# A streaming-encoder block: forty instead of thirty-two first keys through dense tiles

## The chip, the cores and the metric

The kernel runs on one NeuronCore of a Trainium2 chip. The metric is the device time of one execution in microseconds (us). Three runs of the kernel before took 2222.66, 2223.35 and 2226.59 us; the median is 2223.35 us. All data is float32.

The engines are TensorE (PE in the profile; its weight loads are PEld), VectorE (DVE), ScalarE (ACT), GpSimd (POOL) and SyncE (SP). The last two issue the DMAs: POOL on queue q0, SP on queue q1. All queues share the core's 16 DMA engines.

## The reference, cut to what matters

One encoder layer on 256 tokens of width 2048. A token mixer comes first; it is not touched. The second half is a layer of retrieved experts, and each expert is one neuron: a row of 2048 numbers in table U and one in table V, 8 KB each. There are 128 x 128 = 16384 experts.

```python
s_top, i_top = lax.top_k(half_scores, 16)          # per token and head: best 16 of 128 keys, twice
cand_idx = i_top[first] * 128 + i_top[second]      # 256 pairs
best, pos = lax.top_k(cand, 16)                    # best 16 pairs
gates = softmax(best)
act = einsum('td,thkd->thk', x, u_tab[idx])        # x . U row, for 8 heads x 16 choices
w = gates * gelu(act)
y = einsum('thk,thkd->td', w, v_tab[idx])          # sum of weighted V rows
```

An expert's number is 128 times its *first key* plus its second key. So 256 tokens x 8 heads x 16 choices = 32768 rows of U and as many of V are wanted. How often a first key is chosen follows from the reference's fixed inputs. Of the 32768 choices, 24122 have a first key below 96, and 22111 one below 88.

## The kernel before, in words

**Two ways to an expert.** Experts whose first key is below `FIRST_DENSE` (96 before) are gathered row by row. The other 32 first keys are *dense*. For each of them all 128 experts are one tile of 128 x 2048 numbers (1 MiB). TensorE multiplies the U tile by all 256 tokens, whether chosen or not. ScalarE takes the gelu, VectorE multiplies the result by a matrix of gates that is zero where the expert was not chosen, and TensorE multiplies that by the V tile.

**Steps.** The second half is laid out over 256 steps (n, e). n is a group of 128 tokens and one head (0 to 15: eight heads of the first 128 tokens, then eight of the others), and e is a choice (0 to 15). In a step:

- POOL issues an indirect DMA (`gather_row`, L535): U row e of group n, one row for each of 128 tokens, and V row e of group n-1. A token whose expert is dense has an index above the bound, and its row is not fetched. U rows go into a ring of five places, V rows into another of five. A gather waits until its place is free, and POOL issues in order.
- DVE multiplies the U row by the tokens and sums (`reduce_row`, L1561). The product itself is not needed, but it must be written somewhere: `products[n]`, a dead buffer (`h2`, `xr`, later the score keys' buffer `sk`).
- ACT takes the gelu of a group's 16 sums, DVE weighs them with the gates (L1572). Then PE adds the weighted V rows into PSUM (`weigh_row`, L1119), 16 steps behind the U rows.

**Dense work between them.** Tables computed at build time say what rides on which step. `DENSE_U_AT` gives the quarter tiles ("pieces") of `dense_u_piece` (L1141): 20 tiles in the 51 steps (1,13) to (4,15), and 12 in the 60 steps (5,0) to (8,11). `DENSE_V_AT` gives those of `dense_v_piece` (L1153): 32 tiles in 96 steps that end at (15,12). Dense tiles are loaded by SP (L483, L488) into two places of 1 MiB, each of which is filled again when PE has used it. Choosing the experts (DVE, `choice`) is spread over steps (0,4) to (4,15).

**Masks.** In the 64 steps (5,0) to (8,15), four tokens a step, the gates are brought into the dense layout. DVE and ACT make a column mask of each token (L1634, L779/L780), and DVE makes a row mask of a batch of 16 tokens (`mask_rows`, L1626). PE multiplies them (`spread_gates`, L1179), and DVE multiplies the product into the stored activations (`weigh_dense`, L1647; L1649 where the activation is not there yet, and `mix`, L1661, later). The ring of column masks has eight places, so DVE can be at most two steps ahead of PE here.

**Where activations lie.** `dense_act` has room for 32 tiles' activations: 16 in `arena`, 16 in `buf_a`. `sk` is in use until the scores of the query keys are done.

## Time and profile before

| | |
|---|---|
| median of three runs | 2223.35 us |
| the profiled execution | 2222.43 us, span 2220.7 us |
| PE busy | 1924.0 us (87%) |
| DVE busy | 1353.3 us (61%) |
| POOL busy | 796.8 us (36%) |
| ACT busy | 385.3 us (17%) |
| DMA moved | 722.47 MB, mean 325 GB/s |
| row sums (L1561) | 256, from 1006.4 to 2178.9 us |

The span runs from the first instruction to the last; the execution's own time is 1.7 us longer. The experts' half begins at about 1000 us. In it no engine's busy share tells the bound alone, since the mean is over stages. What each stage waits for is read from the stage.

### The profile page before, as it was taken

What the parts mean: (1) busy time and instruction counts of PE and PEld (TensorE: products, weight loads), DVE (VectorE), ACT (ScalarE), POOL (GpSimd) and SP (SyncE); (2) the same over time, 40 slices, a digit from 0 to 9 for tenths busy, and PEclk for the clock granted to TensorE, in tenths of its full rate; (3) what the DMA queues carried; (4) which work ended last, traced back from release to release, by engine and by line L of the source; (5) the groups of instructions that cost most, each with busy time, mean ns of one, the idle gap of its engine ahead of it and who ended that gap; (6) DMA issues with size and microseconds to landing.
All of it is one profiled execution on the core that took longest, in us unless ns stands there. A gap on an engine that the chain in (4) does not pass through costs nothing.

```text
span 2220.7 us, 27840 instructions
## 1 busy us (share of the span) xinstructions
PE 1924.0 (87%) x10667; PEld 1310.0 (59%) x10667; DVE 1353.3 (61%) x2003; ACT 385.3 (17%) x1010; POOL 796.8 (36%) x556
## 2 busy tenths in 40 slices
PE   4899999999999999989788788988975778778776
PEld 4788788888888888878555455555640112112221
DVE  7832377886544541157698898767865544454547
ACT  0122222211000000022132212644430000000001
POOL 1000000000000000014565545776877765656653
PEclk9999999999999999999899999888985888998987
DMA  9973456675765746429899999999999999999997
GB/s 386 423 309 114 155 232 256 264 302 221 284 255 228 278 179 256 160 70 357 329 392 416 409 412 411 405 401 403 386 405 379 405 416 414 402 406 414 400 393 284
DMA packets 104462, 722.47 MB, mean 325 GB/s; under 512 B 29949, under 2 KB 29981, under 8 KB 32045
## 3 DMA queue, kind: packets, MB, share of 16 engines
q0 software_dynamic: 78832, 465.61, 52.7%
q1 hardware_dynamic: 25522, 255.45, 28.8%
q8 instruction: 65, 1.06, 0.2%
q14 instruction: 43, 0.35, 0.0%
HBM read 858.38 MB, written 4.21 MB: 388 GB/s over the span
## 4 chain that ended last, share of the span: by engine, by line
PE 48%; DMA 31%; DVE 8%; issue 7%; POOL 3%; ACT 1%; SPq 0%; POOLq 0%; DVEq 0%
PE ps L876 24%; DMA arena<-expert_v,expert_q 14%; DMA arena<-expert_u,expert 12%; PE ps L884 10%; PE ps L900 4%; PE ps L1119 3%; POOL arena L535 3%; DMA mod_rows<-expert_v,expert_q 2%; DVE work L1561 2%; DMA mod_rows<-expert_u,expert 2%; PE ps L1153 2%; PE ps L1141 1%; PE ps L990 1%; DMA arena<-ada_early 1%; DVE buf_a L1561 1%
## 5 line engine op out<-in xcount | busy, mean ns | idle before, releaser
L1561 DVE CUSTOM_DVE_ANT_0 work<-arena,buf_b 128x2048 f32<-128x2048 f32 x166 | 380.9, 2294 | 266.9 <-DMA arena<-expert_u,expert 266.5
L876 PE MATMUL ps<-buf_a,arena 128*128 128x256 f32 x1920 | 418.5, 379 | 0.9 <-ACT arena L618 0.9
L1119 PE MATMUL ps<-arena,mod_rows 128*32 128x512 f32 x1648 | 254.1, 697 | 188.3 <-DMA arena<-expert_v,expert_q 153.0
L535 POOL DMA_INDIRECT arena<-expert_v,expert_q x206 | 351.7, 1707 | 171.0 <-PE ps L1119 106.9
L876 PEld LDWEIGHTS ps<-buf_a,arena 128*128 128x128 f32 x1920 | 363.5, 190 | 49.9 <-issue 1.2
L535 POOL DMA_INDIRECT arena<-expert_u,expert x205 | 274.7, 1340 | 180.0 <-DVE work L1561 84.4
L523 POOL DMA_DIRECT2D arena<-ada_late x32 | 16.9, 529 | 744.6 <-DVE mod_rows L1313 614.3
L1141 PE MATMUL ps<-arena 128*128 128x256 f32 x1024 | 267.9, 413 | 5.5 <-DMA arena<-dense_u 5.5
L1141 PEld LDWEIGHTS ps<-arena 128*128 128x128 f32 x1024 | 200.0, 203 | 122.2 <-issue 88.6
L1119 PEld LDWEIGHTS ps<-arena,mod_rows 128*32 128x32 f32 x1648 | 38.3, 115 | 300.5 <-DMA arena<-expert_v,expert_q 223.3
L716 ACT ACTIVATE work<-work 32x4 f32<-32x4 f32 (+3 forms) x320 | 66.4, 207 | 556.5 <-DVE work L1561 549.1
L1313 DVE SCALAR_TENSOR_TENSOR mod_rows<-arena,cols,mod_rows 128x4096 f32<-128x4096 f32 x32 | 143.4, 4481 | 13.5 <-DMA arena<-ada_late 10.4
L1153 PE MATMUL ps<-arena 128*32 128x512 f32 x1024 | 133.8, 657 | 0.0
L1561 DVE CUSTOM_DVE_ANT_0 work<-mod_rows,buf_b 128x2048 f32<-128x2048 f32 x42 | 96.4, 2294 | 57.9 <-DMA mod_rows<-expert_u,expert 57.8
L1153 PE MATMUL ps<-arena,buf_a 128*32 128x512 f32 x1024 | 131.2, 646 | 0.0
L884 PE MATMUL ps<-arena,buf_a 128*128 128x256 f32 x512 | 112.3, 379 | 0.0
L876 PE MATMUL ps<-arena 128*128 128x256 f32 x512 | 111.8, 379 | 0.0
L884 PE MATMUL ps<-arena,buf_b 128*128 128x256 f32 x512 | 111.7, 379 | 0.0
L884 PEld LDWEIGHTS ps<-arena,buf_b 128*128 128x128 f32 x512 | 97.1, 190 | 15.7 <-issue 2.8
L900 PE MATMUL ps<-buf_a,arena 128*128 128x256 f32 x384 | 94.7, 411 | 12.3 <-ACT buf_a L591 12.3
L876 PEld LDWEIGHTS ps<-arena 128*128 128x128 f32 x512 | 97.3, 190 | 13.2
L884 PEld LDWEIGHTS ps<-arena,buf_a 128*128 128x128 f32 x512 | 96.9, 190 | 13.0
(256 smaller groups left out, 2078.7 us busy)
## 6 DMA issues: line engine op xcount, KB each, us to landing
arena<-weights SPq DMA_DIRECT2D x62, 2048.0 KB, 8.5
arena<-ada_late POOLq DMA_DIRECT2D x32, 2048.0 KB, 10.4
arena<-ada_early SPq DMA_DIRECT2D x16, 2048.0 KB, 16.9
arena<-dense_u SPq DMA_DIRECT2D x32, 1024.0 KB
arena<-expert_v SPq DMA_DIRECT2D x32, 1024.0 KB
arena<-w_early SPq DMA_DIRECT2D x8, 1536.0 KB, 8.6
arena<-expert_v,expert_q POOLq DMA_INDIRECT x206, 18.3
arena<-expert_u,expert POOLq DMA_INDIRECT x205, 18.3
```

What stands on the lines that cost most here:

```text
L523: pool.dma_start(ada_slot[s], ada_late[ds((i * 2 + s) * P, P), g * ADA_COLS:(g + 1) * ADA_COLS])\
L535: pool.indirect_dma_start(slot, None, table, bass.IndirectOffsetOnAxis(ap=indices[:, n // HEADS, column:column + 1], axis=0), bounds_check ...
L716: last = run(target(k, g), source(k, g), function)
L876: last = mm(ps[:, bank, c * TOKENS:(c + 1) * TOKENS], ring[slot][:, first + k, c * P:(c + 1) * P], rhs[:, k, :], start=(k == 0), stop=(k = ...
L884: last = mm(ps[:, bank, b * COLS:(b + 1) * COLS], lhs[:, k, b * P:(b + 1) * P], ring[slot][:, k, :], start=(k == 0), stop=(k == KT - 1))
L900: last = mm(ps[:, c // 2, c % 2 * TOKENS:(c % 2 + 1) * TOKENS], early_slot[g % 2][:, k, c * P:(c + 1) * P], h_t[:, 2 * g + k, :], start=fi ...
L990: last = mm(ps[:, bank + n // 4, n % 4 * P:(n % 4 + 1) * P], decay[:, n, m], decay[:, n, m], start=True, stop=True)
L1119: last = mm(ps[j * GROUP:(j + 1) * GROUP, n // HEADS * QUADS + g, :], spread_w[n % 2][:, e, :], slot[:, j * QCOLS:(j + 1) * QCOLS], start= ...
L1141: last = mm(ps[:, 4 + a % 2, 0:TOKENS], tile[:, k, :], h2_t[:, k, :], start=k == 0, stop=k == KT - 1)
L1153: last = mm(ps[j * GROUP:(j + 1) * GROUP, r, :], dense_act[a // 16][:, a % 16, r * GROUP:(r + 1) * GROUP], dense_slot[t % 2][:, j * QCOLS: ...
L1313: v.scalar_tensor_tensor(out=sums, in0=ada_slot[s], scalar=cond[:, ds(k, 1)], in1=sums, op0=ALU.mult, op1=ALU.add).then_inc(ada_used[s], 1)
L1561: v.tensor_tensor_reduce(out=products[n], in0=u_slot[s], in1=h2[:, n // HEADS], scale=1.0, scalar=0.0, op0=ALU.mult, op1=ALU.add, accum_ou ...
```

## The change

`DENSE` becomes 40: the first keys 88 to 95 are now dense as well. That adds eight U tiles and eight V tiles, and the bound of the gathers falls from 96 to 88.

The eight new tiles' activations lie in `sk`. It is free for this because the row sums now write their product onto the U row itself. With `products` go two of DVE's waits (n = 1 and n = 3). The wait on the stored residual of the second tokens moves to n = 5, and ScalarE's wait before tile 16 is now on that store as well.

A batch of masks is 8 tokens (40 x 8 = 320 columns of PSUM) in place of 16 (32 x 16 = 512). So there are 32 batches, a row mask every two steps, and `weigh_dense` runs 32 times over three groups of tiles. 26 U tiles ride on the first 51 steps, 14 on the next 60. V tiles ride on 103 steps, from (9,6) on.

```diff
-DENSE = 32
+DENSE = 40
-BATCH = 512 // DENSE
+BATCH = 8
+        ACT_TILES = ((0, 16), (16, 32), (32, DENSE))
+        dense_act.append(sk_cols.rearrange("p (a t) -> p a t", t=TOKENS))
-        products = [h2[:, 1], xr[:, 1], xr[:, 1]] + [sk.rearrange("p c n -> p (c n)")] * (BLOCKS * HEADS - 3)
-        v_steps = row_order[10 * TOPK - 3:16 * TOPK - 3]
+        v_steps = row_order[9 * TOPK + 6:16 * TOPK - 3]
-        BEFORE_MASKS = 20
+        BEFORE_MASKS = 26
-        ACT_DELAY, MIX_DELAY = 2, 6
+        ACT_DELAY, MIX_DELAY, STEPS_OF_BATCH = 2, 3, 2
-            if step in mask_steps and mask_steps.index(step) >= MIX_DELAY and mask_steps.index(step) % 4 == MIX_DELAY % 4:
+            if step in mask_steps and mask_steps.index(step) >= MIX_DELAY and (mask_steps.index(step) - MIX_DELAY) % STEPS_OF_BATCH == 0:
                 if a == 16:
                     act_e.wait_ge(s_ex, HEADS)
-                    wait_for_row(act_e, 3 * TOPK - 1)
+                    act_e.wait_ge(s_mid[1], 16 * QUADS)
-                if n == 1 and e == 0:
+                if n == FIRST_MASKS and e == 0:
                     dve.wait_ge(s_mid[1], 16 * QUADS)
-                if n == 3 and e == 0:
-                    dve.wait_ge(s_kept, HEADS)
-                v.tensor_tensor_reduce(out=products[n], in0=u_slot[s], in1=h2[:, n // HEADS], scale=1.0, scalar=0.0,
+                v.tensor_tensor_reduce(out=u_slot[s], in0=u_slot[s], in1=h2[:, n // HEADS], scale=1.0, scalar=0.0,
-                parts = [(r, 16 * r, min(16 * r + 16, done)) for r in range(2) if done > 16 * r]
+                parts = [(r, first, min(end, done)) for r, (first, end) in enumerate(ACT_TILES) if done > first]
-                        if step % 4 == 0:
-                            mask_rows(step // 4)
+                        if step % STEPS_OF_BATCH == 0:
+                            mask_rows(step // STEPS_OF_BATCH)
```

On PE, at the first dense steps, from (1,13) on, the order before was as follows. L1119 is a V row, four matmuls of 512 columns; L1141 are a dense U tile's matmuls, four to a piece.

```order
L1119 MATMUL ps<-mod_rows 32x512 x4
L1141 MATMUL ps<-arena 128x256 x8
L1119 MATMUL ps<-arena,mod_rows 32x512 x4
L1141 MATMUL ps<-arena 128x256 x4
L1119 MATMUL ps<-arena,mod_rows 32x512 x4
L1141 MATMUL ps<-arena 128x256 x8
```

In the changed kernel the same place reads so (its lines lie two further on: L1121 is the V row, L1143 the dense tile).

```order
L1121 MATMUL ps<-mod_rows 32x512 x4
L1143 MATMUL ps<-arena 128x256 x8
L1121 MATMUL ps<-arena,mod_rows 32x512 x4
L1143 MATMUL ps<-arena 128x256 x8
L1121 MATMUL ps<-arena,mod_rows 32x512 x4
L1143 MATMUL ps<-arena 128x256 x8
```

One piece or two alternated between V rows before. Now there are two behind every V row (three behind two of the 51).

On DVE, two mask steps, late in the mask stage, before. L1561 is the row sum and its read-out, L1634 the column masks, L1626 a row mask, L1647 and L1649 the weighing of a batch.

```order
L1561 ISA work<-arena,buf_b 128x2048
L1561 ISA work 128x1
L1626 TENSOR_TENSOR mod_rows<-cst 128x512
L1634 TENSOR_SCALAR mod_rows<-cst,work 128x128 x2
L1561 ISA work<-mod_rows,buf_b 128x2048
L1561 ISA work 128x1
L1634 TENSOR_SCALAR mod_rows<-cst,work 128x128 x2
```

And two such steps in the changed kernel.

```order
L1561 ISA arena,work<-arena,buf_b 128x2048
L1561 ISA work 128x1
L1626 TENSOR_TENSOR mod_rows<-cst 128x320
L1634 TENSOR_SCALAR mod_rows<-cst,work 128x128 x2
L1561 ISA arena,work<-arena,buf_b 128x2048
L1561 ISA work 128x1
L1634 TENSOR_SCALAR mod_rows<-cst,work 128x128 x2
L1647 TENSOR_TENSOR arena<-arena,ps 128x16x8
L1647 TENSOR_TENSOR buf_a<-buf_a,ps 128x15x8
L1649 COPY buf_a<-ps 128x8
L1649 COPY work<-ps 128x8x8
```

The row sum now writes `arena` (the U row's own place). The row mask has 320 columns, and a batch is weighed every second step instead of every fourth, in four smaller instructions instead of three.

## Rows read from the trace of the kernel before

**Rows 1.** Windows: engines' busy us (instructions), granted PE clock, DMA share, GB/s.

```profile
1000.00:1137.00 137.00, 120.80 (x608) 92.12 (x606) 104.74 (x221) 26.11 (x90) 72.13 (x48) 0.95 0.91 347
1137.00:1387.00 250.00, 207.42 (x1040) 129.39 (x1040) 219.45 (x554) 64.13 (x169) 141.34 (x104) 0.96 1.01 413
1387.00:1672.00 285.00, 240.13 (x1414) 159.75 (x1414) 206.72 (x339) 134.42 (x391) 210.72 (x130) 0.88 1.00 401
1672.00:2179.00 507.00, 381.92 (x2936) 94.24 (x2936) 261.91 (x238) 19.67 (x96) 330.87 (x221) 0.85 1.00 401
2179.00:2221.00 42.00, 26.15 (x152) 7.11 (x152) 31.49 (x58) 7.06 (x27) 10.23 (x10) 0.66 0.74 272
```

**Rows 2.** DMA queues (packets, MB, share of 16 engines), whole span.

```profile
q0 software_dynamic: 78832, 465.61, 52.7%
```

**Rows 3.** DMA queues, 1137 to 1387 us.

```profile
q0 software_dynamic: 14667, 81.36, 79.7%
q1 hardware_dynamic: 2971, 21.59, 20.9%
```

**Rows 4.** DMA queues, 1387 to 1672 us.

```profile
q0 software_dynamic: 18506, 98.14, 86.2%
q1 hardware_dynamic: 2016, 15.73, 13.4%
```

**Rows 5.** DMA queues, 1672 to 2179 us.

```profile
q0 software_dynamic: 31944, 170.72, 84.1%
q1 hardware_dynamic: 4640, 31.98, 15.6%
```

**Rows 6.** Timeline of PE, U stage: start, us, what [idle before].

```profile
1161.16 1.07 PE L1119 MATMUL ps<-arena,mod_rows 128*32 128x512 f32 x8
...
1165.81 1.06 PE L1119 MATMUL ps<-mod_rows 128*32 128x512 f32 x8
...
1168.73 1.06 PE L1119 MATMUL ps<-arena,mod_rows 128*32 128x512 f32 x8
```

**Rows 7.** Waits, 1137 to 1387 us: us in total, times, longest.

```profile
PE ps L1119 <- DMA arena<-expert_v,expert_q: 23.5, 16, 2.9
PE ps L1119 <- DVE mod_rows L1572: 9.3, 3, 5.3
PE ps L1141 <- DMA arena<-dense_u: 5.5, 1, 5.5
PE ps L1119 <- DMA mod_rows<-expert_v,expert_q: 4.3, 3, 1.7
```

**Rows 8.** Timeline: SP issues the first dense tiles; PE begins.

```profile
1131.64 0.80 SPq L483 DMA_DIRECT2D arena<-dense_u  x2
...
1141.80 1.65 PE L1141 MATMUL ps<-arena 128*128 128x256 f32 x3 [5.47 <-DMA arena<-dense_u]
```

**Rows 9.** Timeline of PE, mask stage.

```profile
1600.48 1.06 PE L1119 MATMUL ps<-arena,mod_rows 128*32 128x512 f32 x8
...
1604.21 1.07 PE L1119 MATMUL ps<-arena,mod_rows 128*32 128x512 f32 x8
```

**Rows 10.** Timeline of PE, V stage.

```profile
1816.15 1.07 PE L1119 MATMUL ps<-arena,mod_rows 128*32 128x512 f32 x8 [0.97 <-DMA arena<-expert_v,expert_q]
...
1820.52 1.06 PE L1119 MATMUL ps<-arena,mod_rows 128*32 128x512 f32 x8
```

**Rows 11.** Lines of DVE: count, busy us, mean ns, idle before.

```profile
L1561 DVE CUSTOM_DVE_ANT_0 work<-arena,buf_b 128x2048 f32<-128x2048 f32 x166 | 380.9, 2294 | 266.9 <-DMA arena<-expert_u,expert 266.5
L1561 DVE CUSTOM_DVE_ANT_0 buf_b<-arena,buf_b 128x2048 f32<-128x2048 f32 x13 | 29.8, 2292 | 9.1 <-DMA arena<-expert_u,expert 8.9
L1626 DVE TENSOR_TENSOR mod_rows<-cst 128x512 f32<-128x512 f32 x16 | 11.0, 688 | 3.4 <-ACT cst L772 3.3
L1647 DVE TENSOR_TENSOR arena<-arena,ps 128x256 f32<-128x256 f32 x16 | 6.6, 413 | 3.5 <-PE ps L1179 3.5
L1647 DVE TENSOR_TENSOR buf_a<-buf_a,ps 128x128 f32<-128x128 f32 (+12 forms) x16 | 5.1, 319 | 0.0
```

More of the change, by code:

```diff
@@ L197, in block_kernel @@
         col_mask = gate1[:, 0:MASKS * N_KEYS].rearrange("p (r n) -> p r n", r=MASKS)
-        row_mask = [gate1[:, MASKS * N_KEYS + n * 512:MASKS * N_KEYS + (n + 1) * 512].rearrange("p (t a) -> p t a", t=BATCH) for n in range(2)]
+        row_mask = [gate1[:, MASKS * N_KEYS + n * 512:MASKS * N_KEYS + n * 512 + BATCH * DENSE].rearrange("p (t a) -> p t a", t=BATCH) for n in range(2)]
         ln2q = gate1[:, 0:2 * QCOLS].rearrange("p (a c) -> p a c", a=2)
@@ L269, in block_kernel @@
         at[0] = 0
-        sk = part(2048).rearrange("p (c n) -> p c n", c=2 * HEADS)
+        sk_cols = part(2048)
+        sk = sk_cols.rearrange("p (c n) -> p c n", c=2 * HEADS)
+        dense_act.append(sk_cols.rearrange("p (a t) -> p a t", t=TOKENS))
         pq_t = [part(512) for _ in range(2)]
@@ L1640, in weigh_dense @@
                 dve.wait_ge(s_gmm, (i + 1) * BATCH)
-                spread_gates = ps[:, 6 + i % 2, :].rearrange("p (t a) -> p a t", t=BATCH)
-                parts = [(r, 16 * r, min(16 * r + 16, done)) for r in range(2) if done > 16 * r]
-                parts += [(r, max(16 * r, done), 16 * r + 16) for r in range(2) if done < 16 * r + 16]
+                spread_gates = ps[:, 6 + i % 2, 0:BATCH * DENSE].rearrange("p (t a) -> p a t", t=BATCH)
+                parts = [(r, first, min(end, done)) for r, (first, end) in enumerate(ACT_TILES) if done > first]
+                parts += [(r, max(first, done), end) for r, (first, end) in enumerate(ACT_TILES) if done < end]
                 for r, first, end in parts:
```

## The prediction

> **What bounds the kernel now.** I read the page's slices first, then windows at the borders of the stages, then the DMA queues, the waits and PE's timeline of each. The experts' half starts near 1000 us. The window rows [rows 1] cut it where steps change kind: up to 1137 us the query products still run; the U stage (steps (1,13) to (4,15)) is 1137 to 1387 us, the mask stage 1387 to 1672, the V stage 1672 to 2179, the tail 2179 to 2221. In the three long stages the DMA share is 1.00 to 1.01 and they move 413, 401 and 401 GB/s. PE is busy for 207.4 of 250, 240.1 of 285 and 381.9 of 507 us, DVE for 219.5, 206.7 and 261.9. DVE's own idle time before a row sum is nearly all for the U row's DMA [rows 11]. So from 1137 to 2179 us the DMA engines are the bound, and what counts is bytes. The second thing to see is how near PE stands behind them: it pays for every dense tile.
>
> **Bytes.** A choice with a first key below the bound costs one U row and one V row of 8192 B. The reference's inputs give 24122 choices below 96: 2 x 24122 x 8192 B = 395 MB, and with the late modulation weights on the same queue (2048 x 8192 numbers, 67 MB) and some 3 MB of small loads that is the 465.6 MB of q0 [rows 2], so the count is right. Below 88 there are 22111, so 2 x 2011 x 8192 B = 32.9 MB go. Sixteen tiles of 1.049 MB come: 16.8 MB. Net 16.2 MB less. By stage, with the count of each group of steps:
> - U stage: the gathered rows fall from 9895 to 9140 (x 0.924), so q0's 81.4 MB [rows 3] become 75.2; q1's 21.6 become 27.9 with six more tiles. The sum stays at 103 MB: 0 us.
> - Mask stage: 11990 rows become 10912 (x 0.910), q0's 98.1 [rows 4] become 89.3, q1's 15.7 become 17.8 with two more tiles. 6.7 MB less at 401 GB/s: -16.8 us.
> - V stage: 21029 become 19284 (x 0.917), q0's 170.7 [rows 5] become 156.6, q1's 32.0 become 40.4 with eight. 5.8 MB less at 401: -14.4 us.
> - Before 1137 us: 339 rows, 2.8 MB, at 347 GB/s 8 us, but PE is busy for 120.8 of 137 us with query products that this doesn't shorten. Bounds 0 and -8; I take -3, nearer to PE's end.
> - Tail: its last V rows fall from 1485 to 1387, 0.8 MB or 2 us; PE and DVE work after the last row sum, with the DMA share at 0.74, so -1 (0 to -2).
>
> DMA alone: -35 us.
>
> **PE in the U stage.** This is the dear part. A V row with two pieces takes 4.65 us from start to start, with one piece 2.92 [rows 6]. Before, 80 pieces lay on 51 steps (29 with two, 22 with one): 199 us. Now 104 pieces: 49 steps with two and 2 with three (4.65 and one more piece of 1.73, 6.38): 228 + 13 = 241 us. The stage lasts 250. PE's spare time falls from about 50 to 9 us. What filled it before is 42.6 us of waits [rows 7] and 8 us by which the busy 207.4 exceed 199, at a granted clock of 0.96. Lower bound for the loss: none, if every wait is absorbed (the total is then the DMA's 250). Upper bound: 241 + 8 + 42.6 = 292 us, +42. I take that the 27.8 us of waits for V rows shrink into the spare time: such a wait exists because PE is ahead of the DMA, and a PE that is late doesn't have it. The waits at the start of a group for DVE's weights (9.3) and for the first dense tile (5.5) stay, and most of the slow clock after them: 241 + 9 + 6 + 2 = 258, +8 us.
>
> [...] The trace can't yet say how a fuller PE fares.
>
> **PE later.** A mask step with a piece takes 3.73 us [rows 9]; 56 of 64 have one now, 48 before. If all 64 had, that is 239 us, and at most a quarter of a us more on each step for gate products of 40 columns in place of 32 (16 us): PE needs 239 to 255 us of the 268 that the DMA leaves. In the V stage a V row with two pieces takes 4.37 us [rows 10]; 103 such steps would be 450 us of 493, and only 57 have two. Both fit.
>
> **DVE and ACT.** Row masks: 32 x 320 columns. 512 take 688 ns and 256 about 413 [rows 11], so 320 about 0.48: 15.4 for 11.0 us. Weighing: before 32 products (11.7 us) and 14 copies; now 81 and 43, of 128 columns or fewer. At 0.28 us each (128x256 takes 413 ns, the group of mixed sizes 319) that is 35 for 16 us. DVE gains 24 us: 207 + 24 = 231 of 268 us. It is hidden behind the DMA while DVE keeps its two steps of play; if the cover goes it costs 24. A batch is still weighed two steps behind its last token, so the bound on PE's progress is no tighter than that of the column masks, which DVE meets every step. ACT has 134 of 285. I take +2 for knocks between engines.
>
> **Row sums in place.** Writing `buf_b` takes 2292 ns and writing `work` 2294 [rows 11]. No row shows an output on its own input; bounds 0 and one more pass of 2.29 us for each of 256 (587 us). I take 0: the two output buffers in the rows don't differ by more than 2 ns, though `buf_b` also holds the second input. A U place is freed by the same instruction as before. The waits that go (n = 1, n = 3) weren't late: the DVE idles there for U rows. ScalarE's changed wait is on a store of the mixer's end, which DVE waited for at step (1,0) before; at tile 16 it is long done.
>
> **Sum.** -35 + 8 + 2 = -25 us. The profiled execution took 2222.43, so 2197.4; the median of the runs stands 0.9 us above it: 2198 us.
>
> **Rivals.**
> - *DMA all the way.* PE's waits vanish entirely and the early rows give all: -8 - 16.8 - 14.4 - 2 = -41, 2182 us. For it: PE's 241 us are still under 250. Against: 9 us of play over 51 steps.
> - *A dense tile is late.* The first tile was asked for at 1131.64 and used at 1141.80, so it takes up to 10.2 us to land [rows 8]. A place is refilled while the other is worked off: a tile's work is 2 x 4.65 - 1.0 = 8.3 us, and two tiles fit in 8.3 + 10.2, or 9.25 us each against 9.3 of PE's pace. It is just met. If tiles land in 12 us it is 10.15 each, 26 x 10.15 = 264 us, +14 in place of +8: 2204. If in 14, 11.15, 290 us, +40. [...]
> - *PE takes over and keeps its waits (slower).* Place: steps (1,13) to (4,15). PE waits for V rows; POOL issues in order, a V gather waits for a place that PE frees, and the U gather behind it waits too, so a late PE starves the DMA it then waits for. If all 42.6 us stay, the stage costs +42, and the sum is -35 + 42 + 2 = +9: 2232 us. It decides from the point where PE's stage passes 285 us (+35). For it: two pieces on every step leave no light step to catch up. Against: five places of 4.65 us hold more than one landing time.
> - *Masks in lockstep.* The mask stage keeps its 285 us because DVE, ACT and PE wait for each other at 8-token borders: the gain there goes, -25 + 17 - 2 = -10, 2213 us. Against: DVE 86% and PE 95% of 268 at most.
> - *The rows aren't fewer than counted:* q0's bytes fit the count, so 1 in 100.
>
> **How the numbers follow.** Forecast (-15 to -35) 0.64; DMA all the way 0.10; a gain of 5 to 15 (mask lockstep, or late tiles of 14 us) 0.13; no change 0.05; slower 0.08 (PE with its waits, or the in-place sum dearer than it looks). A measurement here can tell about 0.2% or 4.4 us from no change. Faster 0.87, same 0.05, slower 0.08. The range goes from 2183 to 2216: it leaves out 0.04 below and 0.13 above.
>
> **What would show it.** q0 near 432.7 MB, and q1 16.8 MB above before. The U stage between its first dense piece and (5,0) in about 258 us, PE busy over 93% of it with a clock at 0.96 or above; few waits of PE for V rows, and waits for `dense_u` under 10 us. Mask stage near 270 us, V stage near 493, both with the DMA share at 1.0. Row sums still 2.29 us. Wrong would be: a U stage above 275 us, a DMA share under 0.95 in the mask stage, waits for `dense_u` at many tiles, or row sums above 2.35 us.

## The result, and the profile after

The changed kernel takes 2212.6 us (median of five, 2209.2 to 2216.3) against 2225.3 for the kernel before on the same chip. The ratio is 0.9945, with a 95% interval of 0.9932 to 0.9959: 12.7 us faster where 25 were forecast. The direction was right and 2198 was not. The profiled execution took 2209.24 us with a span of 2207.5, 13.2 below that of before.

The windows of the kernel after, cut at the same steps as [rows 1] (columns: stretch and length, busy time of PE, PEld, DVE, ACT and POOL, granted clock, DMA share, GB/s):

```profile
1000.00:1133.00 133.00, 121.46 (x608) 92.97 (x606) 104.51 (x221) 25.65 (x88) 76.44 (x48) 0.96 0.89 334
1133.00:1382.00 249.00, 239.46 (x1208) 159.37 (x1208) 219.28 (x554) 66.98 (x178) 142.78 (x104) 0.98 1.01 410
1382.00:1665.00 283.00, 249.65 (x1506) 170.09 (x1502) 218.14 (x433) 134.93 (x394) 214.26 (x130) 0.91 0.97 381
1665.00:2166.00 501.00, 404.87 (x3452) 106.73 (x3456) 261.43 (x238) 19.75 (x97) 339.12 (x221) 0.94 0.99 396
2166.00:2207.00 41.00, 24.35 (x152) 6.09 (x144) 31.55 (x58) 7.00 (x27) 9.95 (x10) 0.71 0.73 262
```

The queues of the kernel after, beside [rows 2] (packets, MB, share of 16 engines):

```profile
q0 software_dynamic: 78832, 432.67, 49.8%
q1 hardware_dynamic: 27826, 272.22, 30.7%
```

The bytes are as forecast (432.7, and 16.8 MB more on q1). What they are worth is not. Taken between the starts of the row sums that open each stage:

| stretch | before | after | change | forecast |
|---|---|---|---|---|
| steps before (1,13) | 131.1 us | 127.2 | -3.9 | -3 |
| U stage | 249.5 | 247.9 | -1.6 | +8 |
| mask stage | 285.4 | 283.7 | -1.8 | -16.8, and +2 for knocks |
| V stage | 506.5 | 500.6 | -5.9 | -14.4 |
| tail, from the last row sum | 41.8 | 41.7 | -0.1 | -1 |

The last three columns of the window rows tell the rest. In the mask stage the DMA share fell from 1.00 to 0.97 and the rate from 401 to 381 GB/s, in the V stage from 401 to 396. Fewer bytes moved at a lower rate, for almost the same time. From the mask stage on, some other thing than bytes set part of the time. The experiments look for it.

### The profile page after: what moved, and what is told of

Same layout as the page of the kernel before. It is cut to its first block, busy times and chain, and to the rows that moved or that the text cites. A ratio compares the mean times of both kernels' runs of the same rounds, so it can differ in the third digit from the quotient of the medians.

```text
span 2207.5 us, 29556 instructions
## 1 busy us (share of the span) xinstructions
PE 1986.6 (90%) x11435; PEld 1362.3 (62%) x11435; DVE 1364.1 (62%) x2099; ACT 388.1 (18%) x1020; POOL 814.0 (37%) x556
## 3 DMA queue, kind: packets, MB, share of 16 engines
q0 software_dynamic: 78832, 432.67, 49.8%
q1 hardware_dynamic: 27826, 272.22, 30.7%
## 4 chain that ended last, share of the span: by engine, by line
PE 56%; DMA 28%; issue 6%; DVE 5%; POOL 3%; ACT 2%; SPq 0%; POOLq 0%; DVEq 0%
PE ps L878 24%; DMA arena<-expert_u,expert 15%; PE ps L886 10%; PE ps L1143 7%; DMA arena<-expert_v,expert_q 6%; DMA mod_rows<-expert_v,expert_q 4%; PE ps L1121 4%; PE ps L902 4%; POOL arena L537 2%; PE ps L1197 2%; DVE arena L1561 2%; PE ps L992 1%; DMA arena<-ada_early 1%; DMA arena<-dense_u 1%; PE ps L1181 1%
## 5 line engine op out<-in xcount | busy, mean ns | idle before, releaser
L1561 DVE CUSTOM_DVE_ANT_0 arena<-arena,buf_b 128x2048 f32<-128x2048 f32 x205 | 470.0, 2293 | 264.0 <-DMA arena<-expert_u,expert 262.8
L537 POOL DMA_INDIRECT arena<-expert_v,expert_q x206 | 332.7, 1615 | 168.3 <-PE ps L1121 79.7
L537 POOL DMA_INDIRECT arena<-expert_u,expert x205 | 308.1, 1503 | 157.9 <-DVE work L1561 55.6
L1121 PE MATMUL ps<-arena,mod_rows 128*32 128x512 f32 x1648 | 236.2, 651 | 105.2 <-DMA arena<-expert_v,expert_q 80.4
L1143 PEld LDWEIGHTS ps<-arena 128*128 128x128 f32 x1280 | 241.4, 196 | 133.0 <-issue 92.6
L1143 PE MATMUL ps<-arena 128*128 128x256 f32 x1280 | 316.2, 398 | 6.0 <-DMA arena<-dense_u 5.6
L1121 PEld LDWEIGHTS ps<-arena,mod_rows 128*32 128x32 f32 x1648 | 37.6, 112 | 210.8 <-DMA arena<-expert_v,expert_q 139.6
L1561 DVE CUSTOM_DVE_ANT_0 mod_rows<-mod_rows,buf_b 128x2048 f32<-128x2048 f32 x51 | 116.9, 2291 | 64.5 <-DMA mod_rows<-expert_u,expert 62.6
L1155 PE MATMUL ps<-arena 128*32 128x512 f32 x1024 | 122.8, 615 | 0.2 <-DMA arena<-expert_v 0.2
L1155 PE MATMUL ps<-arena,buf_a 128*32 128x512 f32 x1024 | 122.0, 611 | 1.0 <-DMA arena<-expert_v 1.0
L878 PE MATMUL ps<-arena 128*128 128x256 f32 x512 | 111.8, 379 | 0.0
L878 PEld LDWEIGHTS ps<-arena 128*128 128x128 f32 x512 | 97.3, 190 | 13.2
## 6 DMA issues: line engine op xcount, KB each, us to landing
arena<-expert_u,expert POOLq DMA_INDIRECT x205, 17.3
```

The costliest lines, as they stand in the source:

```text
L537: pool.indirect_dma_start(slot, None, table, bass.IndirectOffsetOnAxis(ap=indices[:, n // HEADS, column:column + 1], axis=0), bounds_check ...
L878: last = mm(ps[:, bank, c * TOKENS:(c + 1) * TOKENS], ring[slot][:, first + k, c * P:(c + 1) * P], rhs[:, k, :], start=(k == 0), stop=(k = ...
L1121: last = mm(ps[j * GROUP:(j + 1) * GROUP, n // HEADS * QUADS + g, :], spread_w[n % 2][:, e, :], slot[:, j * QCOLS:(j + 1) * QCOLS], start= ...
L1143: last = mm(ps[:, 4 + a % 2, 0:TOKENS], tile[:, k, :], h2_t[:, k, :], start=k == 0, stop=k == KT - 1)
L1155: last = mm(ps[j * GROUP:(j + 1) * GROUP, r, :], dense_act[a // 16][:, a % 16, r * GROUP:(r + 1) * GROUP], dense_slot[t % 2][:, j * QCOLS: ...
L1561: v.tensor_tensor_reduce(out=u_slot[s], in0=u_slot[s], in1=h2[:, n // HEADS], scale=1.0, scalar=0.0, op0=ALU.mult, op1=ALU.add, accum_out= ...
```

## The experiments

Each ratio is to the kernel before, run on the same chip; differences between two kernels are taken from their ratios, since the runs were made on several chips.

The expectations name theories by letters. A: a left-out row still costs the DMA engines a fixed time (about 90 ns). B: it costs nothing. C: TensorE is the next bound. D: the DMA engines alone are the bound, and the other engines' waits follow from them. L: the engines wait for each other at the mask borders. P: GpSimd can't issue a gather while VectorE sums a row. V: VectorE's own load is the bound. E and F are told where they come up. Where a kernel leaves work out, its expectation says which.

### Is a left-out row free?

**gathers_alone** has only gathers, 48 in each of six stretches with eight under way; the stretches differ in how many of each eight rows are fetched.

In outline:

```
for s-th gather: wait for place s of 8; indirect_dma_start(slot[s], expert_u, index[:, column], bounds_check=BOUND - 1)
```

> Only indirect gathers, nothing else: six stretches of 48 gathers of 128 rows of 8 KB, at most eight in flight. In a stretch 8, 7, 6, 5 or 4 of every 8 rows are fetched and the rest lie above the bound, spread evenly over the DMA engines; in the sixth a quarter of the rows is above the bound at random. The rest of the layer is left out. Theory A (a row above the bound still takes DMA time): a gather of 8 rows of 8 takes about 2.4 to 2.6 us in a stretch; from the stages of the two traces I work out some 300 ns of one engine for a fetched row and 90 for one above the bound, so each eighth left out saves only (300 - 90) / 1000 = 0.21 us: 2.4, 2.2, 2.0, 1.8 us for 8, 7, 6, 5 of 8. Theory B (such a row is free): 2.4, 2.1, 1.8, 1.5 us. At 4 of 8 GpSimd's own pace of 1.3 us an issue may be the bound. If uneven engines matter, the random stretch is slower than the even 6 of 8.

A gather followed the last after 2.46, 2.15, 1.83, 1.50 and 1.30 us for 8, 7, 6, 5 and 4 of 8 rows (means from the 13th gather of a stretch on). The times of 16 engines per fetched row are 308, 307, 305 and 300 ns; with 4 of 8 GpSimd itself was the limit, at 0.99 us for a gather and 0.30 between two. Three of its windows (POOL busy, clock, DMA share, GB/s), for all rows, 6 of 8 and 6 of 8 at random:

```profile
30.00:120.00 90.00, 32.14 (x33) 1.00 1.01 428
260.00:325.00 65.00, 30.56 (x31) 1.00 1.01 424
505.00:570.00 65.00, 30.31 (x31) 1.00 1.01 423
```

A left-out row is free here. Theory A falls. It falls in the kernel too: in the traces of both kernels a left-out row is a packet of 4 bytes that takes 9 ns of an engine, not 90.

**rows_back** undoes one part: the tiles stay, the rows come back.

```diff
-                                        bounds_check=GATHERED - 1, oob_is_err=False)\
+                                        bounds_check=96 * N_KEYS - 1, oob_is_err=False)\
```

> The changed kernel, but the gathers' bound stays at 96: the rows of first keys 88 to 95 are fetched as before and weighed with zero, so the output is the same. 4022 rows of 8 KB more are fetched, nothing else differs. Theory A (a row above the bound costs about 90 ns of a DMA engine against 300 for a fetched one, and DMA is the bound): 4022 x 210 ns / 16 = +53 us, 2265 us. Theory B (free rows, DMA is the bound): 4022 x 323 / 16 = +81 us, 2293 us. Theory C (the changed kernel is no longer bound by DMA but by TensorE): less, +30 us or under, since the DMA first fills its idle time.

2261.5 us, ratio 1.018 (1.0163 to 1.0197). By the ratios that is 52 us (47 to 57) more than the changed kernel for 32.9 MB, which at 401 GB/s would be 82. Theory A's number, +53, came out, but not for its reason: such a row takes 9 ns. Its mask and V stages:

```profile
1398.00:1692.00 294.00, 250.90 (x1496) 171.65 (x1494) 219.36 (x435) 135.15 (x395) 196.58 (x130) 0.92 1.00 402
1692.00:2200.00 508.00, 400.14 (x3340) 104.82 (x3344) 250.10 (x228) 19.66 (x96) 320.24 (x213) 0.93 1.00 402
```

With the same tiles, masks and matmuls, the rate is back at 402 GB/s and the share at 1.00. So the rate falls with the rows that are left out, though such a row is free by itself. What is missing is speed in fetching the remaining rows.

The queue of the kernel after, in the mask stage (1382 to 1665 us), beside [rows 4]:

```profile
q0 software_dynamic: 18366, 88.77, 80.6%
```

The share times 16 engines and the length of the stretch, over the rows, gives 328 ns per fetched row before and 337 after. By the packets of 8192 bytes alone it is 323 and 330 ns on average, with the same median, 309: some packets take longer, and the others take what they took. The engines are idle for 2 to 3% besides. The two together are the 5% from 401 to 381 GB/s.

### TensorE, the border, the masks, the side changes

**less_pe** leaves out three quarters of the matmuls of every fifth dense tile.

```diff
+                own = (a % 5 == 4)
+                if own and q < 3:
+                    return
```

(Not shown: the same return for the V tile, and the start flag of the quarter that is left.)

> The changed kernel, with three quarters of the matmuls of every fifth dense tile left out (8 U tiles and 8 V tiles; their contribution is wrong), all DMAs as before. TensorE has 8 x 3 x 1.8 us = 43 us less in the U and mask stages and about as much less in the V stage. Theory A (DMA, with its rows above the bound, is the bound, and TensorE costs only the 6.5 us at the border between the U and the mask stage): -3 to -8 us. Theory C (TensorE is the new bound in the mask and V stages): -15 us or more, towards the 2198 us that the bytes alone would give.

2210.3 us, 0.9961 (0.9946 to 0.9975): no gain over the changed kernel's 0.9945, where theory C wanted 15 us and theory A 3 to 8. Its mask stage took 287.8 us, V 494.9. The window still shows the low rate:

```profile
1384.00:1672.00 288.00, 250.78 (x1446) 165.46 (x1446) 218.98 (x435) 135.78 (x397) 216.68 (x131) 0.86 0.97 382
```

**border** moves one tile behind the border of the stages, so that no step there has three pieces (in the changed kernel 24 matmuls of 5.45 us stand before (5,0), and the first mask is 7 us late).

```diff
-        dense_steps = [row_order[TOPK + FIRST_BESIDE + 1:5 * TOPK], row_order[5 * TOPK:9 * TOPK - 4]]
+        dense_steps = [row_order[TOPK + FIRST_BESIDE + 1:5 * TOPK - 2], row_order[5 * TOPK:9 * TOPK - 4]]
-        BEFORE_MASKS = 26
+        BEFORE_MASKS = 25
```

> The changed kernel with 25 instead of 26 U tiles before the masks, on 49 instead of 51 steps: no dense piece on (4,14) and (4,15), so TensorE reaches the transposes of the choices early; 15 tiles on the 60 steps of the mask stage. In the changed kernel DVE waited 7.3 us there for TensorE and ScalarE, and GpSimd 7.0 us, and 16 steps took 6.5 us longer than before. If that wait is what the first 16 mask steps lost: -4 to -7 us. If it is hidden by the DMA's queue or comes back later: within 2 us of the changed kernel.

2213.2 us, 0.9965 (0.9953 to 0.9977): no gain. The first 16 mask steps took 72.9 us instead of 75.7, and the others gave it back: 285.2 in all.

**less_masks** cuts the column masks of all but the first eight tokens to 8 columns.

```diff
+                w = N_KEYS if t < MASKS else 8
-                v.tensor_scalar(col_mask[:, t % MASKS], keys, col_t[:, t:t + 1], gate_t[:, t:t + 1], ALU.is_equal, ALU.mult).then_inc(s_colv, 1)
+                v.tensor_scalar(col_mask[:, t % MASKS, 0:w], keys[:, 0:w], col_t[:, t:t + 1], gate_t[:, t:t + 1], ALU.is_equal, ALU.mult).then_inc(s_colv, 1)
```

(Not shown: ScalarE's two operations, with `w` columns in the same way.)

> The changed kernel with column masks of 8 instead of 128 columns from token 8 on (the gates' product is wrong); row sums, gathers, dense tiles and all waits as before. ScalarE is about 128 x 0.4 us and VectorE 128 x 0.2 us lighter in the mask stage. Theory L (lockstep of the engines over the masks keeps that stage at 284 us): the stage falls to about 270 us, -10 us or more in all. Theories P and D: within 4 us of the changed kernel.

2211.1 us, 0.994 (0.9922 to 0.9957), mask stage 284.8. Neither lockstep at the masks nor their work holds it.

**side_changes** keeps the row sums in place and the masks by 8 tokens, but has 32 dense keys again.

```diff
-DENSE = 40
+DENSE = 32
-        BEFORE_MASKS = 26
+        BEFORE_MASKS = 20
```

> The row sums in place and the masks by 8 tokens, with 32 dense first keys as before (20 tiles before the masks, V tiles on the old 96 steps): the parts of the change that move no bytes. VectorE has 24 us more in the mask stage. If they cost nothing behind the DMA: within 3 us of the kernel before, 2223. If masks by 8 tokens put the mask stage in lockstep (L): +5 us or more there.

2220.6 us, 0.9987 (0.9971 to 1.0002), mask stage 284.9 at 402 GB/s and share 1.00. The side changes cost nothing that can be told from zero. With 32 keys the rate stays at 402.

### GpSimd beside VectorE

The timeline of the kernel after shows what the earlier views hid (start, length, engine, line, operation):

```profile
1375.75 0.99 POOL L537 DMA_INDIRECT arena<-expert_u,expert  x1 [0.30 <-issue]
...
1379.38 2.29 DVE L1561 CUSTOM_DVE_ANT_0 arena<-arena,buf_b 128x2048 f32<-128x2048 f32 x1
...
1379.81 2.73 POOL L537 DMA_INDIRECT mod_rows<-expert_u,expert  x1 [0.30 <-issue]
```

The first gather begins 0.60 us before a row sum (at 1376.35) and takes 0.99 us on GpSimd. The second begins 0.43 us into a row sum, takes 2.73 and ends 0.87 us after it. Over the 157 gathers of the experts' half that begin more than 0.3 us into a row sum the length is about 3.15 us less the time that the sum has run. The kernel before has it too: half of its gathers in the mask stage took under 1.01 us, the others 2.25 on average.

**gathers_and_sums** measures it by itself: the gathers (32% left out at random) alone, beside row sums end to end, beside row sums with a 0.69 us operation between, and beside `tensor_tensor`.

```
v.tensor_tensor_reduce(out=rows[:, 0:2048], in0=rows[:, 0:2048], in1=rows[:, 2048:4096], ..., accum_out=sums)   # 128x2048 f32, 56 times
v.tensor_tensor(rows[:, 0:2048], rows[:, 0:2048], rows[:, 2048:4096], ALU.mult)                                 # 56 times
```

> Only gathers and VectorE work that has nothing to do with them; the rest of the layer is left out. Four stretches of 48 gathers with 32% of the rows above the bound at random, as in the changed kernel: alone; beside 56 row sums of 2048 columns back to back; beside 28 row sums each followed by a short tensor_scalar; beside 56 tensor_tensor multiplications of 2048 columns back to back. In the changed kernel's trace a gather that GpSimd begins x us after the start of a row sum lasts about 3.1 - x us instead of 0.99. Theory P (a row sum holds GpSimd up until it ends): alone about 1.75 us a gather, set by DMA; beside the row sums 2.3 us or more a gather, GpSimd's instruction 2 to 3 us long, DMA share far below 1. Theory D (the long instructions are only GpSimd waiting for a full DMA queue): all four stretches near 1.75 us and near 0.99 us an instruction.

The gathers' mean on GpSimd was 0.99 us alone, 2.03 beside row sums and 2.03 beside `tensor_tensor`. From gather to gather it took 1.74, 2.33 and 2.33 us, once the places were full. Windows of the four stretches (DVE, POOL busy, clock, DMA share, GB/s), the third cut off where its sums end:

```profile
20.00:85.00 65.00, 0.00 (x0) 35.59 (x36) 1.00 1.02 416
100.00:205.00 105.00, 103.44 (x91) 91.29 (x46) 1.00 0.91 305
230.00:305.00 75.00, 73.32 (x75) 67.69 (x25) 1.00 0.75 238
360.00:460.00 100.00, 98.53 (x44) 86.92 (x43) 1.00 0.91 308
```

The same gathers fall from 416 to 305 GB/s. The spacing of the gathers and the rate say the same as GpSimd's own lengths. In each of the three stretches GpSimd issued one gather for every VectorE operation of 2.29 us (46 in 105 us, 25 in 75, 43 in 100): it falls into step with them. That is why the third stretch, with a `tensor_scalar` of 128x1024 between the sums, is the worst. A sum and its `tensor_scalar` take 3.06 us together, and there is still one gather for each pair, now of 2.71 us; the break filled with that operation frees nothing. The mechanism of theory P is shown. Its size in the kernel was tried in five runs. **half_sums** sums half of each row (the output then lacks the other half's share):

```diff
-                v.tensor_tensor_reduce(out=u_slot[s], in0=u_slot[s], in1=h2[:, n // HEADS], scale=1.0, scalar=0.0,
+                v.tensor_tensor_reduce(out=u_slot[s][:, 0:1024], in0=u_slot[s][:, 0:1024], in1=h2[:, n // HEADS, 0:1024], scale=1.0, scalar=0.0,
```

> The changed kernel with row sums over the first 1024 of 2048 columns (half of each dot product is left out); gathers, dense tiles and masks as before. A row sum takes about 1.2 instead of 2.29 us. Theory P (the row sums hold up GpSimd's gathers, so the DMA runs dry at times once its work per step has shrunk to 4.2 us): -8 to -15 us, DMA idle in the mask stage near 0, gathers' mean near 1.2 us. Theory D (DMA alone bounds, its packets only became slower): within 3 us of the changed kernel. Theory L (VectorE, ScalarE and TensorE in lockstep over the masks): most of the gain in the mask stage alone, since VectorE is 70 us lighter there.

2195.3 us, 0.9877 (0.9861 to 0.9894). The mask and V stages of it:

```profile
1378.00:1660.00 282.00, 250.30 (x1523) 170.45 (x1525) 153.27 (x436) 134.61 (x392) 144.15 (x131) 0.93 0.99 391
1660.00:2150.00 490.00, 404.64 (x3444) 108.98 (x3436) 140.55 (x232) 19.66 (x96) 240.02 (x220) 0.94 1.00 401
```

GpSimd's busy time in the masks' stage falls from 214 to 144 us for as many gathers, and the V stage is at 401 GB/s again. By the ratios it is 15 us faster than the changed kernel. But the mask stage took 282.4 us where the changed kernel's took 283.7: of the gain 6.4 us lie before the U stage and 8.2 in the V stage. Theory L, which put most of it into the mask stage, falls. What GpSimd no longer spends in the mask stage it waits instead, for places that TensorE and VectorE free. Its waits for a V place, in the changed kernel and in half_sums (us in total, times, longest):

```profile
POOL arena L537 <- PE ps L1121: 13.4, 14, 2.7
```

```profile
POOL arena L537 <- PE ps L1121: 57.5, 34, 4.6
```

**split_sums** and **split_sums_3** do the whole sum, in two and in three pieces with a short add per group. VectorE has more to do, but no instruction of 2.3 us.

```diff
+                for i in range(3):
+                    cut = slice(i * D_MODEL // 3, (i + 1) * D_MODEL // 3)
+                    sums = act[n % 2] if i == 0 else act_more[n % 2][i - 1]
+                    last = v.tensor_tensor_reduce(out=u_slot[s][:, cut], in0=u_slot[s][:, cut], in1=h2[:, n // HEADS, cut], ..., accum_out=sums[:, e:e + 1])
```

> The changed kernel, complete, with each row sum as two instructions of 1024 columns (sums added once a group). VectorE gets heavier: about 0.2 us more a step, 50 us in all. Theory P (GpSimd's gathers are held up until the running VectorE instruction ends, so halving the longest hold lets them start earlier): 4 to 12 us faster than the changed kernel, so about 2203 us, gathers' mean below 1.5 us. Theory V (half_sums was faster only because VectorE had less to do and rows were released sooner): no faster, or some us slower, than the changed kernel's 2212.

> As split_sums, with three instructions a row sum (683, 683 and 682 columns), about 0.4 us more a step on VectorE. Theory P: as fast as split_sums within 4 us (shorter holds against more instructions), faster than 2212. Theory V: slower than the changed kernel by 3 us or more, since the choosing steps have VectorE 88% busy already.

2202.3 us, 0.9905 (0.9889 to 0.992), and 2201.8 us, 0.9905 (0.989 to 0.992). More work on VectorE in shorter pieces is faster: theory V falls, and these two are the fastest complete kernels of the study. **before_half_sums** and **before_split_sums** make the same edits in the kernel before.

> The kernel before (32 dense first keys) with row sums over half of the columns, as half_sums; half of each dot product is left out. There the DMA share was 1.00 in the mask and V stages. If the hold costs time only where the DMA's work per step has shrunk: -4 to -9 us, all of it before the U stage, where the DMA share was 0.91, and the three long stages within 3 us. If a lighter VectorE is worth the same everywhere: -17 us as between the changed kernel and half_sums.

> The kernel before, complete, with each row sum as two instructions. Theory P: at most 4 us faster than before, since its DMA is busy all the time from 1137 us on and only the stretch before that can gain. It also says how much of split_sums belongs to the change.

2212.1 us, 0.9951 (0.9936 to 0.9966), and 2216.7 us, 0.9967 (0.9956 to 0.9978). So halving the sums gives 11 us (8 to 14) before the change and 15 us (10 to 20) after it, by the ratios. The hold costs both kernels. That it takes more from the changed one, by 4 us, is inside the error of 6. The expectations were missed in size: 11 us came where 4 to 9 were expected, and 7 (5 to 10) where at most 4 were. The place was right for halved sums: 9.3 us lie before the U stage, and the three long stages together changed by 0.6. Cut by the row sums as above, each from one profiled execution:

| kernel | steps before (1,13) | U stage | mask stage | V stage | the three |
|---|---|---|---|---|---|
| before | 131.1 us | 249.5 | 285.4 | 506.5 | 1041.4 |
| before_half_sums | 121.8 | 254.6 | 285.2 | 501.0 | 1040.8 |
| before_split_sums | 130.4 | 250.1 | 284.9 | 502.9 | 1038.0 |
| after | 127.2 | 247.9 | 283.7 | 500.6 | 1032.1 |
| half_sums | 120.8 | 249.6 | 282.4 | 492.4 | 1024.4 |
| split_sums | 129.8 | 249.5 | 281.5 | 493.3 | 1024.3 |
| split_sums_3 | 128.9 | 250.8 | 277.4 | 493.4 | 1021.7 |

Read the last column in pairs. The change shortens the three stages by 9.3 us with whole sums, by 13.7 with sums in two pieces and by 16.4 with halved sums, on both sides each time. The bytes of the mask and V stages were priced at 31.2. So the hold can account for some 7 of the 22 us that are missing, if single executions are to be trusted so far, and 15 are still missing with sums half as long. The rates say the same: with halved sums the mask and V stages run at 405 and 404 GB/s before the change, and at 391 and 401 after it.

### What is left once the hold is smaller

Theory E says TensorE, since GpSimd waited for V places in half_sums. (The expectation has 215 us; the waits of that trace give 57.5 + 16.1 us in the mask stage and 96.5 + 23.4 in the V stage.) Theory F says the transfers themselves. **half_less_pe** and **half_less_both** put the edits of half_sums and less_pe together, and the second less_masks too.

> The changed kernel with row sums over 1024 of 2048 columns, and with three quarters of the matmuls of every fifth dense tile left out (8 of 40 tiles, for U and for V; the output is not the reference's). Row sums of 1024 columns alone gave 2195.3 us, fewer matmuls alone 2210.3. Theory E (once VectorE doesn't hold up GpSimd, TensorE is next: GpSimd waited 215 us for TensorE's V rows there): 2176 to 2188 us, the mask stage near 270 us instead of 282.4 and the DMA queues at 400 GB/s in it. Theory F (the transfers themselves are the limit of that stage, because rows left out at random load the 16 engines unevenly): 2192 to 2196 us, mask stage 280 to 284.

> The same with the column masks of all but the first 8 tokens cut from 128 to 8 columns too. If TensorE, VectorE and ScalarE together paced the mask stage by waiting for each other, it is 5 us or more below the same kernel with full masks. Theory F: within 2 us of it.

2199.0 us, 0.9875 (0.9859 to 0.9892), and 2202.0 us, 0.988 (0.9858 to 0.9903): the ratio of half_sums, 0.9877. The mask stage of half_less_both:

```profile
1378.00:1660.00 282.00, 242.50 (x1438) 161.96 (x1436) 143.87 (x427) 109.65 (x390) 145.19 (x131) 0.89 0.98 389
```

VectorE is idle for half of it, ScalarE for more, TensorE is idle for 14%, and it is still 389 GB/s. Theory E falls. **split_sums_border** and **split_sums_36** try the border's tile and 36 keys in the version of three pieces.

```diff
-DENSE = 40
+DENSE = 36
-        BEFORE_MASKS = 26
+        BEFORE_MASKS = 23
-        v_steps = row_order[9 * TOPK + 6:16 * TOPK - 3]
+        v_steps = row_order[9 * TOPK + 9:16 * TOPK - 3]
```

> Row sums in three pieces, 40 dense first keys, with 25 instead of 26 dense tiles before the masks on 49 steps instead of 51 (no step of three pieces at the border). If the border's burst still costs anything once GpSimd isn't held up, 2196 to 2199 us; if not, 2200 to 2204.

> Row sums in three pieces (as the version of 2201.8 us, output complete), with 36 dense first keys instead of 40: 23 tiles on the steps before the masks, 13 beside them. By bytes alone it lies halfway between 32 and 40 keys, 17 us dearer than 40 in pieces. By what the changes measured (the pieces alone with 32 keys took 2216.7, with 40 keys 2201.8) it is about 2209. If TensorE's waits in the U stage or the border at step (5,0) cost much at 40, it comes to 2198 to 2203.

2204.3 us, 0.9897 (0.988 to 0.9913): nothing from the border. 2216.2 us, 0.9954 (0.9937 to 0.9971): 36 keys are 11 us worse than 40, more than the 7 that were expected from the measured gains and less than the 17 by bytes.

**uneven_rows** and **uneven_rows_5_to_7** test theory F. They are the gathers of gathers_alone with 27% (the mask stage before) and 33% (after) of the rows left out at random, and with eight down to four under way.

```diff
-                    s = g % RING
+                    s = g % PHASES[n][1]
+    return np.random.default_rng(g).random(P) < (0.268 if phase[0] == "random27" else 0.334)
```

> Gathers of 128 rows alone, 48 in each of six stretches, no other engine at work (nothing else of the reference is computed). Stretches: every fourth row left out (96 of 128 fetched), then 27% left out at random (the mask stage of the kernel before; 93.6 fetched), then 33% (that of the changed kernel; 85.5 fetched), each first with eight gathers under way and then the three again with four. Time per fetched row, times 16 engines, with eight: even 305 ns; 27% about 319, 33% about 321. Theory F (what is still missing in the mask stage is unevenness of the 16 engines, which grows with the rows left out): with four under way 27% takes about 345 and 33% 5% more than that, 360 or above. Rival: with four under way 33% is within 2% of 27%; unevenness then costs both kernels alike, and doesn't explain the missing gain.

> The gathers of the run before, 27% and 33% of the rows left out at random, with seven, six and five under way. With eight a fetched row took 323 and 319 ns x 16, with four 346 and 381. In the changed kernel a gather of the mask stage lands a median 15.8 us after its issue and one is issued every 2.22 us, so 7.1 are under way; before 7.8, with half row sums 7.8. Theory F: with seven still within 2% of the price with eight (320 to 330), with six 330 to 340 and 33% dearer than 27% for the first time, with five 335 and 355. If it is already 5% dearer at seven with 33%, the step from 7.8 to 7.1 gathers under way would explain the whole of the missing time in the mask stage; if it is flat down to six, the number under way explains little of it.

Windows of the first (POOL busy, clock, DMA share, GB/s): with eight, every fourth row, 27%, 33%; with four the same:

```profile
20.00:84.00 64.00, 34.61 (x35) 1.00 1.02 424
115.00:180.00 65.00, 33.90 (x35) 1.00 1.01 423
211.00:270.00 59.00, 34.61 (x35) 1.00 1.02 423
305.00:370.00 65.00, 34.46 (x35) 1.00 1.01 422
401.00:471.00 70.00, 34.60 (x35) 1.00 0.99 380
503.00:574.00 71.00, 34.58 (x35) 1.00 0.94 346
```

and of the second: 27% and 33% with seven, with six, with five:

```profile
23.00:87.00 64.00, 34.19 (x35) 1.00 1.02 424
118.00:179.00 61.00, 34.56 (x35) 1.00 1.01 411
210.00:277.00 67.00, 34.62 (x35) 1.00 1.01 419
304.00:365.00 61.00, 34.24 (x35) 1.00 1.00 405
398.00:463.00 65.00, 34.79 (x36) 1.00 1.00 404
494.00:556.00 62.00, 33.97 (x35) 1.00 0.99 390
```

Read them in pairs. With every fourth row left out four under way are enough (422). At random it takes more, and the more rows are left out the more it takes: with eight both shares run at 423; with seven 33% loses 3% against 27%, with six 3%, with five 3%, with four 9%. Each figure is from one stretch of 48 gathers with its own draw of rows, so a difference of 3% is not sure. With four under way a gather takes 2.02 and 2.03 us at 27% and 33%: leaving out more rows saves nothing. That is what an uneven load of the engines would do, if it is chance which of them serve a gather's remaining rows and the fullest ends last; the load of each engine was not looked at.

How many gathers are under way in the kernels follows from the median time to landing. The mask stage of the kernel before, and of the kernel after (issue, count, median us to landing):

```profile
arena<-expert_v,expert_q POOLq DMA_INDIRECT x52, 17.9
arena<-expert_u,expert POOLq DMA_INDIRECT x52, 17.9
```

```profile
arena<-expert_v,expert_q POOLq DMA_INDIRECT x52, 16.0
arena<-expert_u,expert POOLq DMA_INDIRECT x52, 15.9
```

130 gathers in 285 us with 17.9 us each are 8.2 under way; 130 in 283 with 16.0 are 7.3. With half_sums they are 131 in 282 with 17.3, or 8.0. (The trace tells the landing of 39 of the 130 gathers before and of 65 after, so these are rough.) So the changed kernel may sit where the larger share of left-out rows begins to cost. By the pair at seven that would be 3% of 283 us, 8 us at the most, since the pair at eight shows no loss. The fall of the rate from 401 to 381 is 5%.

Two kernels speak against the number under way as the whole cause. In border a gather of the mask stage lands after a median 16.8 us, 131 of them in 285 us, which makes 7.7 under way, and its rate is 381 GB/s all the same. And with halved sums, with 8.2 under way before the change and 8.0 after it, the rate still falls from 405 to 391.

## Why the prediction was off

- **Bytes:** right (432.67 MB on q0, 272.22 on q1).
- **DMA terms of the mask and V stages (-16.8 and -14.4): the step that failed.** It took the rate of before, 401 GB/s with a full share, for the rate after. It was 381 and 396 GB/s, and the stages gave -1.8 and -5.9 us. These two terms were 23.5 us too large. Shown is that the rate falls because more rows are left out: giving the rows back, with all else the same, restores 402 GB/s, and neither fewer matmuls nor smaller masks do. Why it falls stays open. Two mechanisms were found by themselves. GpSimd is held up by VectorE's row sums (2.03 us for a gather in place of 0.99), and that accounts for some 7 of the 22 us by which the three long stages fell short of the 31.2; with halved sums on both sides 15 are still missing. By the medians the difference between what halving gives the two kernels (15 and 11 us) is not clear of the error. Rows left out at random are fetched more slowly when seven or fewer gathers are under way (at 33% 411 GB/s with seven, 405 with six, 390 with five and 346 with four, where eight gave 423); by that at most 8 of the 15 us missing in the mask stage could be explained, and that is argued from gathers without dense tiles, not shown in the kernel. In half_less_both, with all engines lighter, 389 GB/s remain. Not tried was a ring of more than five places, though in half_sums GpSimd, TensorE and VectorE all wait, for places or for rows; nor a change of the dense tiles' share of the queue with the rows as they are.
- **U stage (+8): wrong in size and sign.** It took 247.9 us, not 258, near the 250 that the DMA alone had. TensorE was busy for 239.5 of 249 us (241 was worked out), and of the 42.6 us of waits 9.1 were left, where the forecast kept 15:

```profile
PE ps L1143 <- DMA arena<-dense_u: 5.6, 3, 4.2
...
PE ps L1121 <- DVE mod_rows L1572: 2.9, 1, 2.9
...
PE ps L1121 <- DMA mod_rows<-expert_v,expert_q: 0.3, 1, 0.3
PE ps L1121 <- DMA arena<-expert_v,expert_q: 0.3, 1, 0.3
```

  The waits for V rows are 0.6 us where [rows 7] had 27.8, those for VectorE's weights 2.9 where it had 9.3, those for dense tiles 5.6 and 5.5 (columns: us in total, times, longest). The granted clock rose from 0.96 to 0.98. It stood at 0.50 or 0.51 in four stretches, 20.5 us together, before, and in two of 10.3 us after. Each began during one of TensorE's waits of 2.6 to 5.5 us or at most 1.6 us after it; two more waits of 2.9 and 2.8 us before had no such stretch. The 2 us of slow clock that the forecast kept don't show in the busy time: 239.5 us is less than the 241 without them. A TensorE with 4% to spare absorbed its waits, as the rival *DMA all the way* had it for this stage; its total of 2182 was too low for the same reason as the forecast. This error hid 10 us of the other.
- **Row sums in place (0):** right, 2293 and 2291 ns against [rows 11]:

```profile
L1561 DVE CUSTOM_DVE_ANT_0 arena<-arena,buf_b 128x2048 f32<-128x2048 f32 x205 | 470.0, 2293 | 264.0 <-DMA arena<-expert_u,expert 262.8
```

- **Early steps (-3) and tail (-1):** -3.9 and -0.1.
- ***A dense tile is late*:** no. Tiles of the mask stage land in 8.8 us, not the 10.2 that [rows 8] bounded, and TensorE's waits for `dense_u` in the U stage are the 5.6 us in three shown above:

```profile
arena<-dense_u SPq DMA_DIRECT2D x13, 1024.0 KB, 8.8
```

- ***PE takes over* and *masks in lockstep*:** both refuted, the first by the U stage and less_pe, the second by less_masks. The lockstep rival's number, 2213, is what came out, for another reason.
- **The signs that were named:** "mask stage near 270 us, with the DMA share at 1.0" was the right thing to watch; 283.7 and 0.97 said at once which step had failed. The bound that would have called it wrong, a share under 0.95, was too loose: at 0.97 the stage had already lost nine tenths of its gain.
- **What wasn't looked at:** the lengths of GpSimd's gathers. The trace of before had them: 0.99 us and up to 3.1 for the same instruction.

## What to carry to other kernels

A queue that is full at some rate need not keep that rate when its requests change their shape: here 32.9 MB less of gathered rows were worth 52 us, not the 82 that the old rate gives. Alone, gathers with rows left out at random kept their rate with eight under way (423 GB/s at 27% and at 33%) and lost some with fewer (380 and 346 with four). Before pricing saved bytes, count the gathers under way (time to landing divided by the pace) and run the rows at the new share by themselves. Where GpSimd issues gathers beside VectorE's row sums of 2.29 us, cut the sums into pieces: three pieces made this kernel about 9 us (4 to 13) faster than the change alone, though VectorE worked more.

## What the runs showed of the hardware

A row sum or a `tensor_tensor` of 128x2048 float32 with both inputs in SBUF (2.29 us) holds up a gather that GpSimd begins during it, until about 0.9 us after its end. In gathers_and_sums a gather took GpSimd 0.99 us alone and 2.03 on average beside either; in the mask stages of the kernels before and after it took up to 3.1. A long operation with one input was not tried beside the gathers, so what in the two operations causes it is not shown.

A left-out row costs next to nothing on the DMA engines (in gathers_alone 305 to 308 ns of the 16 engines per fetched row at 6 to 8 of 8; in the kernels 9 ns of one engine), and gathers alone, with eight under way, moved 416 to 428 GB/s where the mixed load of the kernel before got 401 in its mask and V stages.
